# Dilated attention's first keys, values and bias table fetched during the projection before it, and memory attention's four heads interleaved with the decoded sequences

## What was changed

In the dilated stage, the values of sequence 0 go to a place of their own (`VEVEN`, in the room of projection tiles that are now placed lower), which is used by the even sequences; the odd ones use `SPARE`. Values 0 and keys 0 are issued before the wait for the projection's end. The bias table moves into the tiles of x, whose contents are reloaded later, and is issued once the retention states are saved. The reload of x is in two parts, and the other large transfers (`mem_x`, the output `dil_kv`) have other places in the order. In memory attention the scores of head 0 are computed before the last query head is normed; scores are no longer copied out of PSUM but read there; probabilities and values have two buffers; and the decoded sequences' steps stand between those of the prompt heads.

```diff
-        MX = BIG[:, 16:16 + KT, 0:NM]
+        MEM_X = 32
+        MX = BIG[:, MEM_X:MEM_X + KT, 0:NM]
+        VEVEN = at("values", [P, SLOTS, 5 * 2 * P], ZF + 32 * T)
...
-        EVT = A[:, 5888:]
+        EVT = X[:, :, :].rearrange("p k t -> p (k t)")[:, 2048:12 * T]
...
-        def side_pe(pe, w, groups, layer, tile0, n0, cols, late):
+        def side_pe(pe, w, groups, layer, tile0, n0, cols, late, between=None):
...
                 if late + i >= w.n:
+                    if between:
+                        between()
                     sums(i)
...
+        def values_of(b):
+
+            return SPARE if b % 2 else VEVEN
+
+        def values_full(b):
+            return spare_full if b % 2 else even_full
...
-                        pe.wait_ge(spare_full[m // 5], b * 16 + 16)
-                    V = SPARE[:, m // 5, (m % 5) * 2 * P:(m % 5 + 1) * 2 * P]
+                        pe.wait_ge(values_full(b)[m // 5], b // 2 * 16 + 16)
+                    V = values_of(b)[:, m // 5, (m % 5) * 2 * P:(m % 5 + 1) * 2 * P]
...
+        (b_p0, b_p1, b_pt, b_v0, b_v1) = carve([2 * NM, 2 * NM, 2 * NM, NM, NM])
+        b_p, b_v = (b_p0, b_p1), (b_v0, b_v1)
+        b_nm, b_l = ([PMEM[:, 4 * k + 2 * i:4 * k + 2 * i + 2] for i in range(2)] for k in range(2))
+        b_mx, b_r = PMEM[:, 8:10], PMEM[:, 10:12]
...
+            def exponentials(self, i):
+                self.act.wait_ge(sem("att_nm"), self.st.at(i))
+                for q in range(2):
+                    c = slice(q * NM, (q + 1) * NM)
+                    ins = self.act.activation(b_p[i % 2][:, c], PS[:, 4 + i % 2, c], ACT.Exp, bias=b_nm[i % 2][:, q:q + 1], accum_out=b_l[i % 2][:, q:q + 1])
+                ins.then_inc(sem("att_exp"), 1)
...
+            def rest(self):
+                self.exponentials(0)
+                self.value_rows(1)
+                self.exponentials(1)
+                self.decoded()
+                self.turned(0)
+                for i in (2, 3):
+                    self.exponentials(i)
+                    self.turned(i - 1)
+                    self.value_rows(i)
...
+        class MemoryPe:
...
+            def early(self):
+                self.scores(0)
+                after_tiles(self.pe, self.tiles)
+                self.value_rows(0)
+
+            def rest(self):
+                self.scores(1)
+                self.value_rows(1)
+                self.decoded_scores()
+                self.turned(0)
+                self.outputs(0)
+                self.scores(2)
+                self.decoded_turned()
+                self.turned(1)
+                self.value_rows(2)
+                self.outputs(1)
+                self.scores(3)
+                self.decoded_outputs(range(0, 4))
+                self.turned(2)
+                self.value_rows(3)
+                self.outputs(2)
+                self.decoded_outputs(range(4, NB))
+                self.turned(3)
+                self.outputs(3)
+                self.decoded_back()
...
+        class MemoryDve:
...
+            def maxima(self, i):
+                self.dve.wait_ge(sem("att_sc"), self.st.at(i))
+                self.chain(self.dve.tensor_reduce(b_mx, PS[:, 4 + i % 2, 0:512].rearrange("p (q k) -> p q k", q=2), AXX, ALU.max))
+                self.dve.tensor_scalar(b_nm[i % 2], b_mx, -1.0, None, ALU.mult).then_inc(sem("att_nm"), 1)
...
+            def early(self):
+                self.chain(self.dve.memset(m_qb, 0.0))
+                self.maxima(0)
+
+            def rest(self):
+                self.dve.wait_ge(sem("side_done"), 2 * HM * (self.layer + 1))
+                self.decoded_queries()
+                self.maxima(1)
+                self.probabilities(0)
+                self.chain(self.dve.memset(m_pz, 0.0))
+                self.decoded_maxima()
+                self.output(0)
+                self.maxima(2)
+                self.probabilities(1)
+                self.decoded_rows()
+                self.output(1)
+                self.maxima(3)
+                self.probabilities(2)
+                self.output(2)
+                self.probabilities(3)
+                self.chain(self.dve.reciprocal(u_r, u_l))
+                self.dve.wait_ge(sem("mdec_o"), self.layer + 1)
+                self.dve.tensor_scalar(m_o, PS[:, 3, 0:P], u_r, None, ALU.mult).then_inc(sem("mdec_os"), 1)
+                self.output(3)
+                self.dve.wait_ge(sem("mdec_back"), self.layer + 1)
+                self.dve.tensor_copy(HT[:, 0:HM, TP:T], PS[:, 1, 0:P].rearrange("p (h c) -> p h c", h=HM)).then_inc(sem("mdec_done"), 1)
...
-                    after_tiles(sp, s.w_in)
-
                     def dil_keys(b):
                         for j in range(SLOTS):
                             sp.wait_ge(ring_used, s.dil_seg.may_fill(j, b))
-                            sp.dma_start(slot(s.dil_seg, j)[:, 0:2 * NKD], one(a["dil_k"], b * SLOTS + j)).then_inc(ring_full[s.dil_seg.slot(j)], 16)
+                            sp.dma_start(slot(s.dil_seg, j)[:, 0:2 * NKD], a["dil_k"][b * SLOTS + j]).then_inc(ring_full[s.dil_seg.slot(j)], 16)
 
                     def dil_values(b):
                         for j in range(SLOTS):
-                            if not isinstance(b, int) or b:
-                                sp.wait_ge(spare_used, b * SLOTS + (j - SLOTS + 1))
-                            sp.dma_start(SPARE[:, j, 0:5 * 256], one(a["dil_v"], b * SLOTS + j)).then_inc(spare_full[j], 16)
+                            if b > 1:
+                                sp.wait_ge(spare_used, (b - 2) * SLOTS + j + 1)
+                            sp.dma_start(values_of(b)[:, j, 0:5 * 256], a["dil_v"][b * SLOTS + j]).then_inc(values_full(b)[j], 16)
+                    sp.wait_ge(sem("norm_rms"), s.n_mix.at())
+                    dil_values(0)
                     dil_keys(0)
-                    dil_values(0)
-                    dil_keys(1)
-                    with sp.Fori(0, NB - 2) as b:
-                        dil_keys(b + 2)
-                        dil_values(b + 1)
-                    dil_values(NB - 1)
+                    after_tiles(sp, s.w_in)
+                    dil_values(1)
+                    for b in range(1, NB):
+                        dil_keys(b)
+                        if b > 1:
+                            dil_values(b)
...
             pool.dma_start(xf[:, 0:R_END], a["ret_tab"]).then_inc(tables_in, 16)
+            pool.wait_ge(sem("ret_saved"), 32 * H)
+            pool.dma_start(EVT[:, 0:D_BN + NB * NS], a["dil_tab"]).then_inc(tables_in, 16)
+            pool.dma_start(X[:, 12:KT, :], a["x"][:, 12:KT, :]).then_inc(sem("x_back"), 16)
+            pool.wait_ge(spare_full[SLOTS - 1], 8 * NB)
+            pool.wait_ge(spare_used, SLOTS * (NB - 1))
+            pool.dma_start(MX, a["mem_x"]).then_inc(mem_in, 16)
             after_tiles(pool, ev.w_in)
             after_mix(pool)
-            pool.wait_ge(sem("ret_saved"), 32 * H)
-            pool.dma_start(EVT[:, 0:D_BN + NB * NS], a["dil_tab"]).then_inc(tables_in, 16)
-            pool.wait_ge(sem("dil_done"), NB - 2)
+            pool.wait_ge(sem("dil_nm"), NB)
+            pool.dma_start(X[:, 0:12, :], a["x"][:, 0:12, :]).then_inc(sem("x_back"), 16)
             pool.dma_start(o["dil_kv"], BIG[:, DK:DK + 2 * H, :]).then_inc(outs_out, 16)
-            pool.dma_start(X[:, :, :], a["x"]).then_inc(sem("x_back"), 16)
-            pool.dma_start(MX, a["mem_x"]).then_inc(mem_in, 16)
             after_side(pool, 0, HM)
             after_tiles(pool, ev.w_kv)
+            pool.wait_ge(outs_out, out_value["dil"])
...
-                side_pe(pe, s.w_q, groups(4), layer, MQ, HM, T, 1)
-                after_side(pe, layer, 2 * HM)
-                att_pe(pe, s.matt, MK, False)
-                after_att(pe, s.matt)
-                mdec_pe(pe, layer)
+                memory = MemoryPe(pe, s.matt, layer, s.w_q)
+                side_pe(pe, s.w_q, groups(4), layer, MQ, HM, T, 1, memory.early)
+                memory.rest()
...
-                dve.wait_ge(sem("x_back"), 16)
-                dve.wait_ge(outs_out, out_value["nsa" if layer else "dil"])
+                dve.wait_ge(sem("x_back"), 32)
+                if layer:
+                    dve.wait_ge(outs_out, out_value["nsa"])
```

More of the change, by code:

```diff
@@ L54 @@
 PAD = 128
-RQ, RK, RV, RG, DQ, DK, DV, EV_TILES = 0, 8, 16, 24, 32, 40, 48, 56
+RQ, RK, RV, RG, EV_TILES = 0, 8, 16, 24, 56
+DQ, DK, DV, DIL_UNIT = 0, 8, 16, 32
 NQ, KCM, VCM, KSL, VSL, KWN, VWN, LX, LY, GT, OD_TILES = 0, 8, 10, 12, 14, 16, 18, 20, 28, 36, 37
@@ L411, in build @@
         cmp_full = [sem(f"cmp_full{i}") for i in range(SLOTS)]
+        even_full = [sem(f"even_full{i}") for i in range(SLOTS)]
         w_hi, w_lo, w_used = sem("w_hi"), sem("w_lo"), sem("w_used")
@@ L438, in build @@
         sq_in, acc_in = sem("squares_in"), sem("squares_added")
-        m_sqs = [BIG[:, 40 + i, 0:NM] for i in range(2)]
-        m_acc = BIG[:, 42, 0:NM]
+        m_sqs = [BIG[:, 24 + i, 0:NM] for i in range(2)]
```

(167 more changed lines are left out.)

41 lines of the change are left out of this document (removed).

## The program it belongs to

```python
# layer 0: x += [retention || dilated attention](norm(x) @ ev_w_in) @ ev_w_out
# layer 1: x += [sparse attention || RG-LRU](norm(x) @ od_w_in) @ od_w_out
# every layer: x += memory_attention(norm(x)) ; x += mlp(norm(x))
def dilated_attention(q, kx, vx, q_idx):          # 8 heads, head size 128
    for window, dil in ((128, 1), (512, 4), (2048, 16)):
        offs = jnp.arange(window // dil + 1) * dil
        idx = q_idx[:, None] - offs[None, :]      # gathered keys and values
        s = einsum('nthd,ntkhd->nthk', q, kx[:, idx])
        p, m, l = masked_softmax(s, idx >= 0)
        outs.append(einsum('nthk,ntkhd->nthd', p, vx[:, idx]))
        lses.append(m + log(l))
    return softmax(lses) weighted sum of outs
# memory attention: 4 heads; the prompt's 256 queries attend to 256 new memory rows,
# each decoded sequence's 4 queries to its own 256 cached memory rows
```

## Baseline

| what | value |
|---|---|
| time, median of 3 | 3232.13 us |
| time of the profiled execution | 3214.46 us |
| its span | 3212.9 us |
| PE busy | 3038.7 us, 95% |
| DVE busy | 1776.8 us, 55% |
| ACT busy | 1407.5 us, 44% |
| dilated stage: the table's load starts, first split for the output projection starts | 478.41 us, 609.71 us |
| memory attention, layer 0: last query head normed, last output copied | 814.66 us, 849.95 us |
| granted TensorE clock over the whole span | 0.974 |

### Its profile

One profiled execution on the slowest core, in us unless ns is written; L12 is line 12 of the kernel. 1 busy time (PEld: TensorE's weight loads), 2 busy tenths in 40 slices (PEclk: granted clock), 3 DMA queues, 4 the chain that ended last, 5 costly groups with the idle time before them and its releaser, 6 DMA issues.

```text
span 3212.9 us, 60407 instructions
## 1 busy us (share of the span) xinstructions
PE 3038.7 (95%) x23302; PEld 2916.1 (91%) x23302; DVE 1776.8 (55%) x2718; ACT 1407.5 (44%) x1897; POOL 57.3 (2%) x106
## 2 busy tenths in 40 slices
PE   7999997799799999999999998899789999999997
PEld 7999995598699999999999997699689999999997
DVE  5455555456565656566566675555465455454553
ACT  4344672347543333333344386455653333333332
POOL 0000000000000000000001000000000000000000
PEclk9999999899899999999999998999989999999999
DMA  6444429844445546555454445654354444444442
GB/s 234 149 157 146 152 96 378 317 155 174 157 172 189 191 169 201 179 178 201 160 202 163 158 146 188 233 188 163 138 173 168 170 157 170 157 168 163 165 165 100
DMA packets 100179, 569.47 MB, mean 177 GB/s; under 512 B 12194, under 2 KB 13346, under 8 KB 46034
## 3 DMA queue, kind: packets, MB, share of 16 engines
q1 hardware_dynamic: 87698, 520.02, 45.4%
q0 software_dynamic: 8896, 38.70, 3.6%
q10 hardware_dynamic: 3456, 8.91, 0.8%
HBM read 551.82 MB, written 15.76 MB: 177 GB/s over the span
## 4 chain that ended last, share of the span: by engine, by line
PE 90%; DMA 4%; DVE 2%; ACT 2%; issue 1%; SPq 1%; DVEq 0%; POOL 0%; ACTq 0%; POOLq 0%
PE ps L634 28%; PE ps L636 27%; PE ps L642 27%; DMA spare<-in_dil_v 3%; PE ps L1063 0%; DVE x_lo L593 0%; PE ps L1557 0%; SPq L2304 0%; DMA ring<-in_slc 0%; PE ps L2103 0%; DMA spare<-in_slc 0%; PE ps L1423 0%; DMA x<-in_ret_tab 0%; ACT x_hi L587 0%; DMA pages<-in_pages 0%
## 5 line engine op out<-in xcount | busy, mean ns | idle before, releaser
L606 ACT ACTIVATE w_hi<-ring 128x1024 fp32r<-128x1024 f32 (+1 forms) x842 | 856.5, 1037 | 850.6 <-PE ps L642 844.7
L614 DVE TENSOR_TENSOR w_lo<-ring,w_hi 128x1024 fp32r<-128x1024 f32 (+1 forms) x842 | 975.1, 1199 | 52.1 <-ACT w_hi L606 52.0
L634 PE MATMUL ps<-x_hi,w_hi 128*128 128x288 f32 (+1 forms) x4560 | 728.9, 302 | 58.8 <-DVE x_lo L593 30.5
L634 PEld LDWEIGHTS ps<-x_hi,w_hi 128*128 128x128 f32 x4560 | 650.7, 192 | 78.6 <-issue 70.5
L636 PE MATMUL ps<-x_lo,w_hi 128*128 128x288 f32 (+1 forms) x4560 | 709.4, 298 | 0.0
L642 PE MATMUL ps<-x_hi,w_lo 128*128 128x288 f32 (+1 forms) x4560 | 704.0, 296 | 2.0 <-DVE w_lo L614 2.0
L636 PEld LDWEIGHTS ps<-x_lo,w_hi 128*128 128x128 f32 x4560 | 647.4, 192 | 0.0
L642 PEld LDWEIGHTS ps<-x_hi,w_lo 128*128 128x128 f32 x4560 | 642.0, 190 | 2.4 <-DVE w_lo L614 2.4
L634 PE MATMUL ps<-hid_hi,w_hi 128*128 128x288 f32 x2048 | 314.9, 296 | 0.0
L636 PE MATMUL ps<-hid_lo,w_hi 128*128 128x288 f32 x2048 | 314.9, 296 | 0.0
L642 PE MATMUL ps<-hid_hi,w_lo 128*128 128x288 f32 x2048 | 314.9, 296 | 0.0
(11 more groups left out here) (429 smaller groups left out, 1930.2 us busy)
## 6 DMA issues: line engine op xcount, KB each, us to landing
ring<-in_mlp SPq DMA_DIRECT2D x256, 1024.0 KB, 4.8
ring<-in_ev_w_in SPq DMA_DIRECT2D x56, 1024.0 KB, 4.9
ring<-in_od_w_in SPq DMA_DIRECT2D x37, 1024.0 KB, 4.8
ring<-in_w_out SPq DMA_DIRECT2D x32, 1024.0 KB, 4.8
ring<-in_dil_k SPq DMA_DIRECT2D x32, 640.0 KB, 9.2
spare<-in_dil_v SPq DMA_DIRECT2D x32, 640.0 KB, 11.4
ring<-in_mem_w_kv SPq DMA_DIRECT2D x16, 1024.0 KB, 4.8
cmp_pages<-in_cmp POOLq DMA_DIRECT2D x64, 256.0 KB, 2.9
```

Source lines behind the costliest of these rows:

```text
L606: act.activation(WH[:, (w.chunk + c) % CHUNKS, 0:cw], slot(w.seg, j)[:, half * CH:half * CH + cw], ACT.Copy).then_inc(w_hi, 1)
L614: dve.tensor_tensor(WL[:, (w.chunk + c) % CHUNKS, 0:cw], slot(w.seg, j)[:, half * CH:half * CH + cw], WH[:, (w.chunk + c) % CHUNKS, 0:cw]. ...
L634: pe.matmul(bank, WH[:, buf, k * P:(k + 1) * P], hi[:, half * kc + k, 0:cols], start=(half == 0 and k == 0), stop=False)
```

## Forecast, written ahead of the run

The prediction took transfers to bound the dilated stage and engines waiting for each other to limit memory attention. It counted 27 us and 20 us, together 47 us less, for 3185 us, range 3174 to 3198 us.

## On the chip

Faster: a run takes 1.7% less time than it did.

The kernel after takes 3175.08 us (median of 4, 3171.1 to 3179.7) against 3231.64 us before (median of 4 taken with it, 3223.42 to 3232.57): a ratio of 0.9831, 95% interval 0.9809 to 0.9853, some 55 us less. The profiled executions show less of it: 3214.46 us before and 3179.7 us after, spans of 3212.9 and 3178.1 us, 34.8 us apart.

The account below looks back on a forecast made before the run.

Parts of the forecast that it names:

- the first cause: Dilated stage: with its transfers the limit, fewer of them inside it end it near 582 us instead of 609 us, 27 us.
- The table's wait: Start of the dilated stage: the wait for the bias table, 8.3 us, is taken off the chain.
- the moved bytes: Dilated stage: most of 6.8 MB in three transfers, about 16.4 us, travels under the output projection instead, 16 us.
- what comes back: Output projection: contention of the moved transfers with its first weights returns 2 to 4 us of the 16 us.
- the first sequence's 5.2 MB: Dilated stage: these bytes are in place before it starts, leaving seven sequences at 12.6 us, 88 us of transfers.
- Memory attention: Both layers: interleaved decoded sequences fill PE's softmax gaps and the scores' copy goes; 10 us per layer, 20 us in both.
- The rival: Output projection: transfers moved behind the dilated stage starve it, the clock falls, some 50 us lost, 3240 us; chance of slower 0.03.

## Looking back

### Why the prediction came out, and where its steps missed

The prediction was 3185 us with a range of 3174 to 3198 us; 3175.08 us was measured, inside it at its low end. The direction and the first cause were right, three steps were not, and that the total fits is in part luck, as the balance below shows.

**The main cause, forecast right: fewer bytes in the dilated stage.** The stage was forecast to end 27 us earlier; it takes 106.5 us where it took 134.3 us, 27.8 us less (105.9 and 134.1 us in second profiles). Three runs divide this. With only the three large transfers (the output of keys and values, the reload of x, the memory rows; 6.8 MB) held back until the last values had landed, the old stage became 15.9 us shorter. With the first keys and values put back behind the projection, the new stage became 7.2 us longer; with the bias table put back behind the mixing, 4.9 us longer. Together 28.0 us, as much as the whole. The first was measured in the kernel before and the other two in the kernel after, so that the sum agrees so closely is in part chance. The second place for values has no run of its own; that it made no step shorter is read from the traces, where the DMA engines run at 411 to 416 GB/s in both kernels and the waits of its steps start 12.1 to 13.3 us apart in the kernel after and 12.6 to 13.0 us apart in the kernel before, its long step aside.

**Terms of that sum were mis-sized.** The forecast's own terms do not add up to its 27 us: the table's wait and the moved bytes, less what comes back, give 20 to 22 us, and with the 12.6 us that the first sequence's 5.2 MB take at 416 GB/s, 33 to 35 us. These 5.2 MB are worth 7.2 us. The table's wait was put at 8.3 us and is worth 4.9 us, since transfers went on behind it. The moved bytes were put at 16 us with 2 to 4 us given back as contention. Their 16 us are right. What is given back depends on what lands first: with nothing else changed, the memory rows landed 30.7 us after their issue, ScalarE stood waiting, PE idled 9.9 us, and the kernel took 3224.8 us against 3228.3 us, no difference that can be told. The change issues the memory rows first and some 18 us earlier, and its output projection takes 113.4 us, as before (113.5 us): nothing is given back. Order and time of issue were changed together, so their shares are not known.

**Memory attention: the mechanism was right, the size was not.** 10 us per layer were forecast from the gaps that the decoded sequences would fill. 6.8 and 5.3 us were measured in one pair of profiles, and 5.9 and 5.7 us with the interleaving alone. The step that failed is the one that took the decoded scores as compute only. Four sequences' keys and values (4 MB) can be loaded only when the room of the split weights is free, after the last query tile. Behind four heads they had time to land. Moved forward, the scores wait for them; the chain shows 9.18 us of transfer. With these loads left out, in one execution, each stretch fell by a further 4.0 and 5.2 us, to 10.8 and 10.5 us under before, the size forecast. A single profile gives these sizes only roughly: over all profiles with every load the new stretch takes 64 to 70 us and the old one 72 to 76 us.

**Not foreseen: stalls in the final MLP.** The profiled execution of the kernel before took 3214.46 us, but most of its executions take 3223 to 3233 us. A second profile of the same binary shows where 13.4 us of that are: two stalls of 2.6 us on PE in the final MLP, each with a return at the lower clock (eight matmuls in 1.92 us, 1.07 us at the full clock). Of the four profiles of kernels with the old memory attention three have them (852.2, 853.3 and 855.0 us for the final MLP, and 839.9 us in the fourth); of the six with the new one none (839.8 to 840.0 us, and 819.6 us). With the memory attention alone changed the kernel took 3193.3 us against 3225.6 us, ratio 0.9887 (0.9837 to 0.9937), more than twice what its own two stretches show. So part of the measured gain, about 13 us in most executions, goes with the rewritten memory attention but does not lie in it. The code of the MLP is the same in both kernels, only its place in the program differs.

What the stalls go with is in the traces. In the second and third pass of the loop that stalls, all three profiles with stalls have 18 packets of 16 KB on the instruction queue q8, one or two of them at each stall, and the seven without stalls have none there. So in the executions that stall the loop's instructions are loaded again. The Trainium skill (Advanced Engine Details and Errata, ISA Cache) says that a sequencer's instruction cache has lines of 16 KB or 256 instructions, 128 KB in all on TensorE. The trace agrees on the size of a line: each packet has 16 KB. That the loads are the cause is read from their coming together, in ten profiles of ten, and no run changed them alone. Why one execution loads the loop again and another of the same binary (the kernel before) does not is open, and so is what the memory attention has to do with it.

**Not foreseen: a longer sparse stretch.** Code that the change hardly touches takes 123.9 us and not 114.9 us. In five profiles with the new dilated stage and all loads it is 119.2 to 125.8 us, in four with the old one 114.6 to 115.8 us. PE's waits there (kernel before, then after) show more time on those loads of selected rows that go to the ring:

```profile
PE ps L2103 <- DMA ring<-in_slc: 4.4, 3, 1.7
```

```profile
PE ps L2169 <- DMA ring<-in_slc: 8.3, 3, 3.4
```

With the loads that go to the spare room (3.9 us before, 2.9 us after) PE waits 11.2 us for selected rows and not 8.3 us, so the waits themselves are a third of the 9 us. The granted clock falls too, 0.89 over the stretch and not 0.94. With half of the cached memory rows left out the stretch took 115.8 us again with the new dilated stage, so the cause isn't the dilated stage alone. It stays open.

**The balance.** Dilated stage 28 us, memory attention 12 us, the MLP's stalls 13 us, less 6 to 9 us in the sparse stretch: 44 to 47 us. The interval of the measured ratio says 47 to 62 us. The last few us are in executions that have no trace. Without the MLP's stalls, which the forecast did not know, the change would have come to 31 to 34 us, or 3198 to 3201 us, at the upper end of the range or over it. Memory attention fell 8 us short and the sparse stretch lost 6 to 9 us; that 3175 us lies inside the range all the same rests on 13 us that were not in the sum, and that is luck.

The rival, that the moved transfers starve the output projection and end it all at 3240 us, did not come true for the change, but the run with the transfers alone showed PE idle for 9.9 us in the output projection and back at the lower clock. The cause there was not a lack of output weights, as the rival had it, but ScalarE's wait for the memory rows ahead of its next split.

### What to carry to other kernels

In a stage whose DMA engines are full, count bytes: each MB moved out of it was worth up to 2.3 us here (15.9 us for 6.8 MB), and the order and the issue time of what was moved decide whether it is given back. Before work is pulled forward, look at when its operands can land, not only at the gap that it would fill. And when one profile lies 15 us off the usual time of its own binary, take a second one before the difference of two profiles is read as the effect of a change.

### What the runs showed of the hardware

- PE stopped for 2.6 to 4.3 us where an outer loop returns to its start, in some executions and not in others of the same binary, with no wait that the profile names; 16 KB of instructions are loaded at each stop, and executions without stops load none in these passes; with the slow restart two such stops cost 12 to 15 us.
- In one execution PE ran the whole final MLP at 1.04 us for eight matmuls of 128x288, in the others at 1.07 us, at a granted clock of 1.00 in both: 20 us of 840 us. The first MLP of that execution took 827.5 us, as in the others (827.3 us after). Executions that lie 33 to 42 us under the median of their kernel (3141, 3167 and 3195 us, of three kernels) may be of this kind; they have no trace.
- PE restarts slowly: after 9.9 us of idle eight matmuls took 2.26 us, later 1.07 us; the granted clock was 0.70 over the 17 us around it.
